# A feed-forward block's first chunk: the up tiles as a Strassen quad instead of direct groups

**Profiler page.** The page is one execution under the profiler, slowest core; times in us unless marked ns, Lnnn a source line. Parts: engine busy times, 40 slices in busy tenths (PEclk is TensorE's granted clock), DMA queues, the critical chain, the costliest instruction groups (busy, mean ns, idle before and its releaser), DMA issues.

```text
span 1762.4 us, 23988 instructions
## 1 busy us (share of the span) xinstructions
PE 1752.1 (99%) x8497; PEld 1453.7 (82%) x8497; DVE 1132.3 (64%) x1927; ACT 733.2 (42%) x1486; POOL 249.7 (14%) x555
## 2 busy tenths in 40 slices
PE   9999999999999999999999999999999999999998
PEld 7888888888888888888888888888888888888886
DVE  5328888888775774443555655776656655567676
ACT  5316666666643233343221123343333333344553
POOL 3321222222210001111100112101011000000011
PEclk9999999999999999999999999999999999999999
DMA  7421222222143223337635712223233322673443
GB/s 244 144 85 57 76 74 73 73 73 72 49 144 95 72 66 130 104 102 259 219 132 167 240 60 83 96 96 142 93 111 109 105 89 102 228 279 100 145 143 126
DMA packets 138047, 213.80 MB, mean 121 GB/s; under 512 B 7569, under 2 KB 94097, under 8 KB 136930
## 3 DMA queue, kind: packets, MB, share of 16 engines
q1 hardware_dynamic: 109200, 108.54, 19.6%
q0 software_dynamic: 28752, 104.04, 16.2%
q10 hardware_dynamic: 2, 0.00, 0.0%
HBM read 150.17 MB, written 62.39 MB: 121 GB/s over the span
## 4 chain that ended last, share of the span: by engine, by line
PE 98%; DVE 1%; ACT 1%; DMA 0%; issue 0%; POOL 0%; POOLq 0%; DVEq 0%; ACTq 0%
PE ps L2343 26%; PE ps L2678 22%; PE ps L2546 17%; PE ps L2734 12%; PE ps L2427 10%; PE ps L2351 3%; PE ps L2443 3%; PE ps L2465 2%; PE ps L2467 1%; DVE ring L1564 0%; DMA x_tile<-in_x_dram 0%; ACT e_t L1089 0%; ACT ring L968 0%; DVE e_t L1667 0%; DVE d_op L1564 0%
## 5 line engine op out<-in xcount | busy, mean ns | idle before, releaser
L2734 PE MATMUL ps<-d_op 128*128 128x512 f32 x924 | 210.3, 389 | 0.1
L2734 PEld LDWEIGHTS ps<-d_op 128*128 128x128 f32 x924 | 173.3, 188 | 36.8 <-DVE d_op L1564 0.5
L2678 PE MATMUL ps<-s_op,t_op_T 128*128 128x512 f32 x720 | 169.9, 389 | 0.0
L2427 PE MATMUL ps<-xn,ring 128*128 128x512 f32 x672 | 167.0, 398 | 0.0
L2678 PEld LDWEIGHTS ps<-s_op,t_op_T 128*128 128x128 f32 x720 | 135.1, 188 | 28.1
L2427 PEld LDWEIGHTS ps<-xn,ring 128*128 128x128 f32 x672 | 122.3, 188 | 24.2
L2546 PE MATMUL ps<-s_op,x_op_T 128*128 128x512 f32 x576 | 135.9, 389 | 0.0
L2546 PEld LDWEIGHTS ps<-s_op,x_op_T 128*128 128x128 f32 x576 | 108.1, 188 | 22.5
L2678 PE MATMUL ps<-hn,t_op_B 128*128 128x512 f32 x480 | 115.1, 389 | 0.0
L2678 PEld LDWEIGHTS ps<-hn,t_op_B 128*128 128x128 f32 x480 | 90.1, 188 | 18.7
L1676 DVE CUSTOM_DVE_ANT_0 ps<-ps,mask 128x256 f32<-128x256 f32 (+7 forms) x128 | 94.5, 780 | 12.2 <-PE ps L2443 11.1
(11 more groups left out here) (270 smaller groups left out, 3361.4 us busy)
## 6 DMA issues: line engine op xcount, KB each, us to landing
pair<-in_w_gate_up_dram SPq DMA_DIRECT2D x20, 1024.0 KB, 5.2
rf_pieces<-s_scratch SPq DMA_DIRECT2D x74, 256.0 KB, 2.6
x_pair<-in_w_in_dram SPq DMA_DIRECT2D x16, 1024.0 KB, 6.7
raw<-in_w_in_dram SPq DMA_DIRECT2D x26, 512.0 KB, 4.0
s_scratch<-gated_ff POOLq DMA_DIRECT2D x40, 256.0 KB, 2.5
gate_in<-gate_scratch POOLq DMA_DIRECT2D x18, 512.0 KB, 3.6
v_scratch<-v_out POOLq DMA_DIRECT2D x32, 256.0 KB, 2.6
vh<-v_scratch POOLq DMA_DIRECT2D x16, 512.0 KB, 5.1
```

The lines of the kernel that those rows point to most:

```text
L2427: last = pe.matmul(ps[:, proj_bank(first, half), :], proj_weights(which, par, a)[:, P * k:P * (k + 1)], xn[:, b, k, HALF * half:HALF * (ha ...
L2678: last = pe.matmul(ps[:, bank, :], t_op[name][:, a, k, :], block(b, k), start=opens and (k, a, b) == (0, HH, HH), stop=(k, a, b) == (3, LL ...
L2734: last = pe.matmul(ps[:, DOWN_BANKS[product][i], :], d_op[:, g % 4, a, P * i:P * (i + 1)], d_op[:, g % 4, 2 + b, :], start=opens and (a, b ...
```

**Old kernel.**

- time, median of 3 runs: 1764.18 us (1764.01 to 1764.57)
- profiled execution: 1763.94 us, its span 1762.4 us
- granted TensorE clock: 0.999
- TensorE busy (PE): 1752.1 us, 99% of the span
- VectorE busy (DVE): 1132.3 us, 64%
- ScalarE busy (ACT): 733.2 us, 42%
- GpSimd busy (POOL): 249.7 us, 14%
- chain that ended last: PE 98%
- its quads' line, L2678: 22% of the span

**Reference program.**

```python
hn = rms_norm(x, g_pre_ffn[l])
gu = jnp.einsum('bsd,df->bsf', hn, w_gate_up[l])
hf = jax.nn.silu(gu[..., :D_FF]) * gu[..., D_FF:]
ff = jnp.einsum('bsf,fd->bsd', hf, w_down[l])
x = x + rms_norm(ff, g_post_ffn[l])
```

**Change tried.** The first chunk's gate tiles stay direct (four groups). Its up tiles become a quad of kind 1, ahead of the 20 others, with its own order of passes for the products that take S3, S2 and S1: the eight matmuls that need only an S's high part come first, the four with its low part last. VectorE makes the whole values of two blocks of hn (w00, w10) within the residual of rows 6 and 7, and the other two piece by piece as rows end. The low part of S4 is made behind the first quad on VectorE, its high part behind the first quad on ScalarE. The loads of the first pairs of weights are moved; the DRAM buffer of the first chunk, its copies, `hidden` and `first_sums` fall away. The diff's core:

```diff
-    GROUPS = G_FFN + 8
+    GROUPS = G_FFN + 4
+        w00 = at("w00", [P, 4, HALF], F32, RF + 16384)
+        w10 = at("w10", [P, 4, HALF], F32, RF + 24576)
-        QUADS = 2 * (FC - 1)
+        QUADS = 2 * FC - 1
...
             load(tile_of(w_gate_up, 0))
-            load(tile_of(w_gate_up, FF))
+            load(tile_of(w_gate_up, P))
...
-            sp.wait_ge(m_lo, TT)
+            sp.wait_ge(w_lo, n.at())
+            load_pair(1, True, FF)
+            sp.wait_ge(s_summed, 4)
             load_pair(0, True, 2 * P)
-            load(tile_of(w_gate_up, P))
-            load(tile_of(w_gate_up, P + FF))
-            sp.wait_ge(w_lo, n.at())
-            load_pair(1, True, 2 * P + FF)
+            load_pair(1, False, 2 * P + FF)
...
-            silu_half(0)
...
+            first_gate(0, 0)
+            first_gate(1, 0)
+            act.wait_ge(s_summed, 1)
+            s_hi_of(3)
+            act.wait_ge(pair_landed[1], 16)
+            t_hi_of("T3", 1, True)
+            t_hi_of("B11", 1)
+            first_gate(0, 1)
+            t_hi_of("B21", 1)
+            t_hi_of("T2", 1, True)
             act.wait_ge(s_summed, 2)
-            s_hi_of(3)
             s_hi_of(1)
-            split_next()
+            first_gate(1, 1)
             act.wait_ge(s_summed, 3)
             s_hi_of(2)
...
+            t_hi_of("T4", 1, True)
...
+            act.wait_ge(s_summed, 4)
+            ff_quad(1, first=True)
+            s_hi_of(4)
+            ff_quad(0)
             ff_quad(1)
...
+                if i == TT - 2:
+                    dve.wait_ge(m_lo, TT)
+                    hn_whole_rows(4)
+                    whole(w00[:, :, :], hn, 0, 0)
+                if last:
+                    whole(w10[:, :, :], hn, 1, 0)
+                    dve.wait_ge(groups_done, G_FFN)
+                    hn_whole_rows(6)
+                    whole(s_raw[1][:, LL, :, 0:2 * P], hn, 0, 1, 0, 2 * P)
...
-            dve.wait_ge(groups_done, G_FFN)
-            whole(s_raw[2][:, LL], hn, 0, 0)
+            hn_whole_rows(TT - 1)
+            whole(s_raw[1][:, LL, :, 2 * P:3 * P], hn, 0, 1, 2 * P, P)
+            whole(s_raw[1][:, HH, :, 0:3 * P], hn, 1, 1, 0, 3 * P)
             hn_lo(TT - 1)
...
+            whole(s_raw[1][:, LL, :, 3 * P:HALF], hn, 0, 1, 3 * P, P)
+            s_sum(3, w00[:, :, :], s_raw[1][:, LL], ALU.subtract)
+            dve.wait_ge(pair_landed[1], 16)
...
+            t_sum("T3", 1)
+            whole(s_raw[1][:, HH, :, 3 * P:HALF], hn, 1, 1, 3 * P, P)
+            t_sum("T2", 1)
+            t_sum("T4", 1)
+            s_lo_of(3, 1)
+            t_lo_of("T3", 1)
+            t_lo_of("B11", 1)
...
+            s_sum(1, s_raw[1][:, LL], s_raw[1][:, HH], ALU.add)
...
+            s_sum(2, s_raw[1][:, LL], w00[:, :, :], ALU.subtract)
+            t_lo_of("B21", 1)
+            t_lo_of("T2", 1)
+            t_sum("T1", 1)
...
+            s_sum(4, w10[:, :, :], s_raw[2][:, LL], ALU.subtract)
...
+            s_lo_of(2, 3)
+            t_lo_of("T4", 1)
+            s_lo_of(1, 3)
+            ff_quad(1, first=True)
             s_lo_of(4, 4)
-            ff_quad(0, first=True)
+            ff_quad(0)
             ff_quad(1)
-            first_sums()
...
-            for _ in range(2):
-                job(hn)
+            def first_product(bank, name, j, n_hi, n_lo, opens=False):
+                block = s_block(j)
+                pe.wait_ge(s_hi, n_hi)
+                for k in range(4):
+                    for a in (HH, LL):
+                        pe.matmul(ps[:, bank, :], t_op[name][:, a, k, :], block(HH, k),
+                                  start=opens and (k, a) == (0, HH), stop=False, skip_group_check=True)
+                pe.wait_ge(s_lo, n_lo)
+                for k in range(4):
+                    last = pe.matmul(ps[:, bank, :], t_op[name][:, HH, k, :], block(LL, k),
+                                     start=False, stop=k == 3, skip_group_check=True)
+                last.then_inc(products_done, 1)
...
-            pe.wait_ge(s_lo, 1)
-            ff_quad(0, first=True)
-            for j in range(4):
+            for j in range(2):
                 wait_evacuated(pe, g, j - 4)
-            ff_quad(1, first=None)
+            ff_quad(1, first=True)
+            for j in (2, 3):
+                wait_evacuated(pe, g, j - 4)
+            ff_quad(0, first=None)
+            ff_quad(1)
```

More of the change, by code:

```diff
@@ L206, in build @@
         row = at("row", [P, D], F32, RT)
-        silu = at("silu", [P, S], F32, RM)
-        hf_raw = at("hf_raw", [P, S], F32, RM + 4096)
         g_post_ffn_b = at("g_post_ffn_b", [P, D], F32, RM)
@@ L263, in build @@
         u_dram = nc.dram_tensor("u_scratch", (4 * P, S), F32).ap()
-        h0_dram = nc.dram_tensor("h0_scratch", (2 * P, S), F32).ap()
         s_dram = nc.dram_tensor("s_scratch", (7, FC * P, HALF), F32).ap()
@@ L320, in build @@
         silu_ready, hidden_ready = sem("silu_ready"), sem("hidden_ready")
-        first_ready, first_stored = sem("first_ready"), sem("first_stored")
         hf_stored = [sem(f"hf_stored{i}") for i in range(4)]
@@ L334, in build @@
         s_stored = dict(zip(("S1", "S2", "S3", "S4"), late_landed))
-        first_again = late_landed[4:6]
         op_hi, op_lo, td_made = sem("op_hi"), sem("op_lo"), sem("td_made")
@@ L578, in load_s @@
                 if name in A_PART:
[L579 to L586, removed]
+                    sp.wait_ge(hf_stored[A_PART[name]], 16 * (c + 1))
                 else:
-                    sp.wait_ge(first_again[1], 80)
+                    sp.wait_ge(s_stored[name], 16 * (c + 2))
                 sp.dma_start(s_piece(g), src).then_inc(d_landed[g % 6], 16)
@@ L881, in _ @@
             residual(1, TT - 1, last=True)
[L884 to L893, removed]
             hidden, made_n = Count(), Count()
@@ L921, in store_chunk @@
                 made_n.next(4)
[L923 to L927, removed]
+            store_chunk(0)
+            with turns(pool, FC - 1, {hidden: 4, made_n: 4}) as it:
+                store_chunk(it + 1)
             for name in ("S3", "S1"):
-                pool.wait_ge(s_stored[name], 16 * FC)
+                pool.wait_ge(s_stored[name], 16 * (FC + 1))
             pool.dma_start(g_post_ffn_b[:, :], g_post_ffn[0, :].partition_broadcast(P)).then_inc(g3_landed, 16)
@@ L1375, in _, with first_gate @@
             hn_hi(TT - 1)
-            def silu_half(half):
+            def first_gate(f, half):
                 act.wait_ge(groups_done, g.at(1))
-                act.activation(silu[:, HALF * half:HALF * (half + 1)], ps[:, g.slot(4), :], ACT.Silu)\
-                    .then_inc(evacuated[g.slot(4)], 1)
+                act.activation(gated_part(f, half), ps[:, g.slot(4), :], ACT.Silu).then_inc(evacuated[g.slot(4)], 1)
                 g.next()
@@ L1410, in ff_quad @@
                 t_hi_of("T1", kind, True)
-                if kind == 1:
+                if kind == 1 and not first:
                     silu_of(1, 1).then_inc(silu_ready, 1)
@@ L1483, in _ @@
                 wait_evacuated(act, g, half - 2)
-            silu_half(0)
-            g.next()
-            silu_half(1)
-            split_next()
-            g.next()
+            first_gate(0, 0)
[8 more added lines that the diff above has]
+            t_hi_of("T2", 1, True)
             act.wait_ge(s_summed, 2)
-            s_hi_of(3)
             s_hi_of(1)
-            split_next()
+            first_gate(1, 1)
             act.wait_ge(s_summed, 3)
             s_hi_of(2)
[L1495 to L1508, removed]
-            ff_quad(0, first=True)
+            t_hi_of("T4", 1, True)
+            for j in range(4):
+                wait_evacuated(act, g, j - 4)
+            act.sem_inc(silu_ready, 3)
+            act.sem_inc(last_gate_read, 1)
+            act.wait_ge(s_summed, 4)
+            ff_quad(1, first=True)
+            s_hi_of(4)
+            ff_quad(0)
             ff_quad(1)
@@ L1749, in _, with whole @@
                 step_of(1, i, last=True)
-            def whole(dst, a, kh, half):
-                s = slice(HALF * half, HALF * (half + 1))
+            def whole(dst, a, kh, half, col=0, cols=HALF):
+                s = slice(HALF * half + col, HALF * half + col + cols)
                 did(dve.tensor_tensor(dst, a[:, HH, 4 * kh:4 * kh + 4, s].bitcast(F32),
@@ L2002, in hn_lo, with hn_whole_rows @@
                     transposed_lo(b, lambda s: hn[:, s, 4 * b:4 * b + 4, bass.ds(i * P, P)])
+            def hn_whole_rows(n):
+                dve.wait_ge(tr_free[0], TT + HEADS * TT + n)
+                dve.wait_ge(tr_free[1], TT + HEADS * (TT + TT // 2) + n)
             def residual(b, i, first=False, last=False):
@@ L2033, in _ @@
             residual(0, 0, first=True)
-            with turns(dve, (TT - 2) // 2, {r: 2, g: 4, tile: 2, trs: 4}) as it:
+            for it in range((TT - 2) // 2):
                 residual(1, it * 2 + 1)
@@ L2130, in ff_quad @@
                     hidden_s4()
-                if first:
```

(52 more changed lines are left out.)

**After the run.** New time over old: 1.0024, so close to no change.

The kernel after takes 1768.71 us (median of 13 runs, 1767.42 to 1769.31) against 1764.18 us of before in the same comparison (13 runs, 1763.42 to 1764.96): 4.5 us more, ratio 1.0024 with a 95% interval of 1.0016 to 1.0032. The forecast, 1766.4 us, made it 2.2 us slower; the measured time lies 0.1 us beyond the end of the range.

The account below looks back on a forecast made before the run. The prediction took TensorE to bound the kernel, its matmuls following without a gap where the change acts. 1764.2 - 2.7 (fewer matmuls) + 5.0 (wait before B22) = 1766.5 us; it predicted 1766.4 us, range 1762.6 to 1768.6.

Parts of the forecast that it names:

- 12 matmuls less: On TensorE: four direct groups (96 matmuls) removed and one quad (84) added, which saves 2.7 us.
- about 5.0 us of waiting for the low part of S4: TensorE stands before B22 at 1164.1 and waits some 5.0 us for VectorE, ready about 1169.1; smaller waits vanish into this.
- the second quad's weights coming late: Strongest way beyond the bound: weights 2 us late shift VectorE's chain, TensorE waits 7 us, 1768.5 us; slower overall 0.23.
- The early block values fit into VectorE's idle time before the residual of rows 6 and 7: VectorE's idle time, such as 4.37 us waiting for rstd, takes these values, so the last transposes come as before.
- VectorE needs 38.2 us from the last rows' sums to S4's low part: From 1130.98, eight operations of 2048 elements (18.0 us) and 31 of 512 (20.2 us) end at about 1169.1.
- The second quad's weights land just as VectorE wants them: The pair of weights is asked for near 1148.7, after S4's sum, and lands 5.2 us later, just as VectorE wants it.
- After B22 the quads run as before: Behind B22 on TensorE nothing changes and the wait of some 5.0 us isn't won back.

**Why the prediction had the wait right and the time 2.3 us short.**

The forecast was 1766.4 us (its terms add up to 1766.5): 12 matmuls less (2.7 us), about 5.0 us of waiting for the low part of S4, and no other effect. Measured were 1768.71 us against 1764.18. **The main cause is that TensorE stands before the second quad's B22 product for 4.05 us, since VectorE makes the low part of S4 only behind all its work for the first quad, and that TensorE's clock then falls to half, so that this product takes 4.43 us and not 2.72.** With S4's parts made inside the first quad instead, the same operations in another order, the kernel took 1762.71 us, 6.0 us less than after the change (6.4 with each taken from the kernel before that ran beside it); the two effects together are 5.8 us in the trace. The range of the forecast ended at 1768.6 us for the sake of a rival, the second quad's weights coming late, that did not occur; that the time lies only 0.1 us beyond this end is luck.

- *12 matmuls less, 2.7 us.* Right by the trace: the quad's products of twelve matmuls follow at 2.72 us. With S4's wait taken away the kernel is 1.9 us faster than before (1762.71 against 1764.58; by the interval of the ratio 0.0 to 3.2 us). Its trace shows 1.3 us of the 2.7 lost again, most of it the 0.83 us by which the first quad's product T1 starts late there.
- *The early block values fit into VectorE's idle time before the residual of rows 6 and 7.* Right: of 4.37 us of idle time in row 7, 0.88 us are left, and from the start of the direct groups to the last transposes it takes 8.35 us, where it was 8.31. Made late instead, in VectorE's chain before S4, the two values cost 4.8 us more (the median, 9.3 against 4.5 us over the kernel before; 3.6 to 5.9 us in its four runs).
- *VectorE needs 38.2 us from the last rows' sums to S4's low part.* Right: from 1131.65 to 1169.65 it is 38.0 us, for the eight operations of 2048 elements and 31 of 512 that were counted. The Trainium skill, page "VectorE: DVE Perf Modes", section on the TRN2 errata, gives (N + 151)/0.96 ns for a float32 tensor_tensor of N elements; the trace agrees, with 2.29 us at 2048 and 0.69 us at 512.
- *TensorE waits about 5.0 us in all, smaller waits merging into the one before B22.* Right: 0.84 us before T1, some 0.2 us inside the products split into high and low part, and 4.05 us before B22, 5.1 us together.
- *The second quad's weights land just as VectorE wants them, and their coming late is the way to a longer time.* The first half is right: VectorE's first sum of them started at 1154.92, 0.60 us behind the start of the operation before it, as VectorE's operations of 512 elements do without a wait. So the second half, the rival, did not occur.
- *After B22 the quads run as before, so the sum is -2.7 + 5.0.* The quads do run as before: from the product behind B22 to the end both kernels take 592.8 us. But the sum has no term for B22 itself, and gives no reason for that: this is the step that failed. The granted clock was 1.00 up to the wait and 0.50 from 1170.6 to 1172.6, and B22 lost 1.71 us. With 16 matmuls that nothing reads in the place of the idle time, the clock stayed at 1.00, B22 took 2.85 us, and the kernel took 1766.98 us, 1.7 us less (2.1 with each taken from the kernel before that ran beside it), though S4's low part was waited for as before. The Trainium skill, page "TensorE: Matmul & The Clock Gate", Part 1, says that the clock gate goes by how busy TensorE has been, and lists a half and a full state; the trace agrees, with 0.50 and 1.00.

With this term the sum is -2.7 + 5.1 + 1.7 = 4.1 us. The profiled pair differs by another 0.44 us, most of which (0.35) arose in the first 20 us of the kernel, far from the change; among the profiles of the five kernels the direct groups start between 1119.5 and 1120.4, so this part looks like scatter. The interval of the ratio, 2.8 to 5.6 us, holds 4.1.

Left open: that T1's wait of 0.84 us comes of ScalarE's copy of bank alpha, which ended at 1157.28, 0.10 us ahead of T1, and stands on ScalarE behind T3 of the next quad, was read from the trace and not tried. What the new order of passes (an S's low part last) is worth alone was not measured either.

**What to carry to other kernels.**

When work on the bounding engine is cut, look at what that work gave another engine time for: here 96 direct matmuls, 21.8 us of TensorE, had given VectorE time to make the sums, and with a quad in their place, which needs those sums, VectorE's chain of 38 us up to S4's low part ended 4.05 us too late. Count that chain up to each thing that the bounding engine will need, and put what it needs first ahead of what it needs later; the order alone, with no operation less, was worth 6.0 us. A wait of some microseconds on TensorE has to be priced with the slower matmuls behind it.

**What the runs showed of the hardware.**

A single wait was enough to lower TensorE's clock, in a kernel whose TensorE is busy for 99% of the span: 4.05 us of idle time cost 1.71 us on top, while the 0.84 us before T1 left the granted clock at 1.00. The records of idle time still show 1.00 (1166.0 to 1169.6); the lower clock shows only in the matmuls behind the wait, and from 1173.6 on it is full again. In the kernel with the block values made late it fell twice, behind idle times of 4.4 and 3.5 us by the records: to 0.50 from 1155.1 to 1156.4, and to 0.50 from 1176.8 to 1178.2. The products behind them took 4.15 and 4.31 us and not 2.72. With 16 matmuls that nothing reads put into the idle time, of which 0.25 us was left, the clock stayed at 1.00.
